# A dense block inside the delta rule, a value block inside attention, an earlier feed-forward tail, and weight buffers divided 4 raw / 8 split

### What is the reference?

```python
qkv = silu(causal_dwconv(concat([gq, gk, gv]), gdn_conv_w))
q, k = l2norm(cq), l2norm(ck)
o = gated_delta_rule(q, k, v, g, beta)          # chunked: a triangular inverse per head
y = sigmoid(gate_fox) * (fox_attention(fq, fk, fv, log_f) @ w_branch_fox) \
  + sigmoid(gate_gdn) * (rmsnorm(o) * silu(gz) @ w_branch_gdn)
h = h + y @ w_out
h = h + (silu(u_gate) * u_val) @ w_down         # up = causal_dwconv(rmsnorm(h) @ w_up)
for i in range(4):                              # mixers: dsa, swa, mla, dsa
    x = x + mixer[i](rms_norm(x))
    x = x + square(relu(rms_norm(x) @ w_up_2)) @ w_down_2
```

### What does the change do?

Four things are done at once. The rings become `RAW` 4 and `SPL` 8; GpSimd's DMA scratch is set to 4096 bytes. In the delta rule the first query block `blk_fqk[0]` is put in eight pieces between the small matmuls, its result is parked in `pts_t`, the splitting of the next block is spread over the levels, the rows for the norms are built inside the last value block, query products and key transposes move into the levels, and the two subtractions of a level become one. In the sliding-window layer the value block is done between the first scores, and its splitting and that of the output block move into the attention core. In the tail of the first feed-forward part the down product waits for the low parts only before its third matmul pair.

```diff
-RAW, SPL = 8, 4
+RAW, SPL = 4, 8
...
-    nc = bacc.Bacc("TRN2", target_bir_lowering=False, num_devices=1)
+    nc = bacc.Bacc("TRN2", target_bir_lowering=False, num_devices=1, dynamic_dma_scratch_size=4096)
...
+            def first_query_block(k):
+                _, c0, _, g = items[blk_fqk[0]]
+                if k == 0:
+                    pe.wait_ge(blk_free(g), g // 2)
+                use(c0 + k // 2, None, [bank(g, t) for t in range(NT)], hTh, hTl, k - k % 2, k == 0, k == KD - 1,
+                    range(k % 2, k % 2 + 1))
...
-            delta_rule_pe(pe, M, transposes, feature_transpose)
-            for m in range(6, 10):
+            delta_rule_pe(pe, M, transposes, feature_transpose, first_query_block)
+            for m in range(7, 10):
                 block_mm(fm_blocks[m])
...
+            dense(0)
+            dense(1)
+            evacuated(pe, blk_gv[1])
+            gate_sums_pe(pe, M)
             decay(0)
+            key_products(0)
+            key_products(1)
             decay(1)
+            dense(2)
             decay(2)
+            first_transposes(0)
+            dense(3)
+            key_products(2)
             decay(3)
+            first_transposes(1)
+            dense(4)
+            key_products(3)
+            dense(5)
+            first_transposes(2)
+            dense(6)
+            dense(7)
+            first_transposes(3)
...
                     if level < 5:
-                        V.tensor_tensor(TTc[:, units(g), :], TTc[:, units(g), :], new_t, ALU.subtract)
-                        last = V.tensor_tensor(TIc[:, units(g), :], TIc[:, units(g), :], new_i, ALU.subtract)
+                        pair = both_inverses[:, :, 4 * W * g:4 * W * (g + 1)]
+                        last = V.tensor_tensor(pair, pair, both_parts(g), ALU.subtract)
...
+                    c = {(4, 1): 0, (4, 3): 1, (5, 1): 2, (6, 1): 3}.get((level, g))
+                    if c is not None:
+                        next_low(c)
...
                 block_mm(q1, within=inside_q1)
-                block_mm(b["v"])
...
                 scores(0)
+                if n % 3 == 1:
+                    value_chunk(0)
                 for i in range(PAIRS + 3):
                     if i + 1 < PAIRS:
                         scores(i + 1)
+                    if n % 3 == 1 and i == 0:
+                        value_chunk(1)
...
                         if lows is not None and k < 2:
-                            pe.wait_ge(ul_done, lows + k)
+                            pe.wait_ge(uh_done, lows + k)
                         use(c + k, j, [acc(2 * t + cb) for t in range(NT)], uTh, uTl, kk,
-                            first and kk == 0, last and kk == 1)
+                            first and kk == 0, last and kk == 1, low_ready=None if lows is None else lows + kk)
```

More of the change, by code:

```diff
@@ L618, in delta_rule_act, with decayed_keys @@
                 last.then_inc(sem("de_done"), 1)
-            silu(4)
+            park()
             upto(act, "bias_out", 16)
             act.wait_ge(sem("g_eg"), 1)
-            for g in range(2):
+            def decayed_keys(g):
                 upto(act, "kt_done", g + 1)
@@ L634, in delta_rule_act @@
                     A_(UTs[part, g % 2, 0:4 * W], up(g % 2)[part, 0:4 * W], ACT.Copy).then_inc(sem("iuc_done"), 1)
-                    if level == 4 and g == 0:
+                    c = {(3, 1): 0, (3, 3): 1, (4, 3): 2, (5, 1): 3}.get((level, g))
+                    if c is not None:
+                        next_high(c)
+                    if (level, g) == (1, 3):
+                        silu(4)
+                    if (level, g) == (4, 0):
                         silu(5)
+                    if level == 4 and 1 <= g < 3:
+                        decayed_keys(g - 1)
                 if level >= 5:
@@ L765, in norm_sums_dve, with delta_rule_dve, next_low, decayed_products @@
             V.tensor_scalar(nr[:, 8 * m:8 * m + 8], acc(3).rearrange("p (n e) -> p n e", e=64)[:, :, 0], EPS, None, ALU.add).then_inc(sem("nr_in"), 1)
[L767 to L773, removed]
+        def delta_rule_dve(dve, V, link, conv_tap, rests):
             def attention_product(g):
                 upto(dve, "qk_done", g + 1)
-                V.tensor_tensor(group(DT, g), acc(g), group(DT, g), ALU.mult).then_inc(sem("at_done"), 1)
+                V.tensor_tensor(group(DT, g), acc(g % 2), group(DT, g), ALU.mult).then_inc(sem("at_done"), 1)
+            def next_low(c):
+                rests(blk_fqk[1], c, c + 1)
+            def decayed_products(g):
+                upto(dve, "kk_done", g + 1)
+                upto(dve, "de_done", 2 * g + 2)
+                V.tensor_tensor(group(DA, g), up(g % 2), group(DA, g), ALU.mult).then_inc(sem("aa_done"), 1)
             def first_inverse(g):
                 upto(dve, "bt_done", g + 1)
-                turned = (up if g < 2 else tpb)(g % 2).rearrange("p (u s) -> p u s", s=P)
+                turned = (up(g) if g < 2 else acc(g)).rearrange("p (u s) -> p u s", s=P)
                 straight = first_b(g).rearrange("p (u s) -> p u s", s=P)
@@ L788, in first_inverse @@
                 last.then_inc(sem("t_upd"), 1)
[L790 to L795, removed]
             upto(dve, "g_eg", 1)
             link(V.scalar_tensor_tensor(nbeg, eg, -1.0, beta[:, 1, :], ALU.mult, ALU.mult))
[L798 to L803, removed]
+            decayed_products(0)
+            conv_tap(4, 1)
+            decayed_products(1)
             first_inverse(0)
+            decayed_products(2)
+            conv_tap(4, 0)
             first_inverse(1)
-            attention_product(0)
-            attention_product(1)
+            decayed_products(3)
             first_inverse(2)
             first_inverse(3)
-            attention_product(2)
-            attention_product(3)
             for level in range(1, 7):
@@ L828, in delta_rule_dve @@
                     last.then_inc(sem("t_upd"), 1)
-                    tap = {(1, 3): 3, (2, 1): 2, (2, 3): 1, (3, 1): 0}.get((level, g))
+                    if level in (1, 3) and g == 3:
+                        attention_product(level - 1)
+                        attention_product(level)
+                    tap = {(1, 3): 3, (2, 1): 2, (3, 0): 1, (3, 2): 0}.get((level, g))
                     if tap is not None:
                         conv_tap(5, tap)
+                    c = {(4, 1): 0, (4, 3): 1, (5, 1): 2, (6, 1): 3}.get((level, g))
+                    if c is not None:
+                        next_low(c)
             for g in range(2):
@@ L1094, in gate_sums_pe, with norm_rows_pe, delta_rule_pe @@
             upto(pe, "gains_done", 2)
-            M(acc(2, 8), tri[:, :], gg[:, 1, :], start=True, stop=True)
-            M(acc(2, 8, 8), sgt[:, :], gg[:, 0, :], start=True, stop=True).then_inc(sem("gc_ps"), 1)
-        def delta_rule_pe(pe, M, transposes, feature_transpose):
+            M(up(0, 8), tri[:, :], gg[:, 1, :], start=True, stop=True)
+            M(up(0)[:, 8:16], sgt[:, :], gg[:, 0, :], start=True, stop=True).then_inc(sem("gc_ps"), 1)
+        def norm_rows_pe(pe, n):
+            upto(pe, "nr_done", n // 2 + 1)
+            if n == 1:
+                upto(pe, "nr_in", 4)
+            if n >= 2:
+                upto(pe, "nn_done", n - 1)
+            for i in range(4):
+                col = 4 * n + i
+                last = pe.transpose(acc(2 + n % 2)[:, i * P:(i + 1) * P], nr[:, col:col + 1].broadcast_to([P, P]),
+                                    ident[:, :])
+            last.then_inc(sem("rb_done"), 1)
+        def delta_rule_pe(pe, M, transposes, feature_transpose, dense):
             cq = slot(CQ).rearrange("p (h s) -> p h s", s=S)
@@ L1107, in decay @@
                 upto(pe, "gs_done", g + 1)
-                if g >= 2:
-                    upto(pe, "de_done", 2 * g - 3)
+                if g == 0:
+                    upto(pe, "nn_done", 8)
+                else:
+                    upto(pe, "de_done", 2 * g - 1)
                 for i in range(4):
                     behind = hid[:, (g % 2) * COLS + i * P:(g % 2) * COLS + (i + 1) * P]
-                    M(acc(2 * (g % 2), P, i * P), tri[:, :], behind, start=True, stop=True)
-                    last = M(acc(2 * (g % 2) + 1, P, i * P), behind, tri[:, :], start=True, stop=True)
+                    M(acc(2, P, i * P), tri[:, :], behind, start=True, stop=True)
+                    last = M(acc(3, P, i * P), behind, tri[:, :], start=True, stop=True)
@@ L1114, in decay, with key_products @@
                 last.then_inc(sem("rr_done"), 1)
-            def norm_rows(n):
-                if n >= 2:
-                    upto(pe, "nn_done", n - 1)
-                for i in range(4):
[L1120 to L1123, removed]
+            def key_products(g):
+                if g == 0:
+                    upto(pe, "gc_done", 1)
+                if g >= 2:
+                    upto(pe, "t_upd", g - 1)
+                for i in range(4):
+                    t, h = uh(4 * g + i)
```

(147 more changed lines are left out.)

86 lines of the change are left out of this document (30 added, 56 removed).

### What did one profiled run look like?

How to read it: one execution, slowest core, us unless ns; L and a number is a source line. 1 busy time by engine, 2 the same in 40 slices (tenths; PEclk the granted TensorE clock), 3 DMA queues, 4 the chain that set the end, 5 groups by cost and what they waited for, 6 DMA issues and landing times.

```text
span 1711.7 us, 26975 instructions
## 1 busy us (share of the span) xinstructions
PE 1643.7 (96%) x9586; PEld 1384.6 (81%) x9586; DVE 1132.8 (66%) x1928; ACT 932.7 (54%) x1590; POOL 218.3 (13%) x260
## 2 busy tenths in 40 slices
PE   7997999999999988999998999998999999899998
PEld 6777988887888876888887788887688888688887
DVE  5666554556777769776567665667866565976564
ACT  5463455644555477654446654448754446765443
POOL 3024520100000008110003000003100000700000
PEclk9998999999999999999999999999999999999999
DMA  8540056546556462566664366643366665246662
GB/s 278 142 136 23 3 162 183 172 136 208 165 172 194 145 196 82 160 187 191 187 186 151 105 184 187 194 148 126 103 206 188 191 195 155 76 150 192 187 195 74
DMA packets 159538, 270.30 MB, mean 158 GB/s; under 512 B 15244, under 2 KB 44379, under 8 KB 159451
## 3 DMA queue, kind: packets, MB, share of 16 engines
q1 hardware_dynamic: 157931, 263.35, 49.9%
q0 software_dynamic: 1504, 5.79, 1.0%
q10 hardware_dynamic: 16, 0.00, 0.0%
HBM read 268.04 MB, written 1.07 MB: 157 GB/s over the span
## 4 chain that ended last, share of the span: by engine, by line
PE 84%; DVE 6%; ACT 5%; POOL 3%; issue 2%; DMA 0%; DVEq 0%; SPq 0%; ACTq 0%; POOLq 0%
PE p_AC L2694 13%; PE p_AC L2696 12%; PE p_AC L2698 12%; PE p_UP L2729 6%; PE p_TP L2729 6%; PE p_UP L2694 5%; PE p_UP L2696 5%; PE p_UP L2698 5%; PE p_TP L2780 4%; PE p_TP L2731 3%; PE p_UP L2731 3%; ACT t_wh L1460 1%; DVE t_wl L2149 1%; PE p_AC L2717 1%; PE p_AC L2715 1%
## 5 line engine op out<-in xcount | busy, mean ns | idle before, releaser
L2149 DVE TENSOR_TENSOR t_wl<-t_raw,t_wh 128x1024 fp32r<-128x1024 f32 (+3 forms) x519 | 605.5, 1173 | 442.1 <-ACT t_wh L1460 439.0
L1460 ACT ACTIVATE t_wh<-t_raw 128x1024 fp32r<-128x1024 f32 (+2 forms) x525 | 528.8, 1015 | 535.5 <-PE p_AC L2698 261.2
L2694 PE MATMUL p_AC<-t_wh,t_uTh 128*128 128x512 f32 (+1 forms) x612 | 190.2, 392 | 3.9 <-DVE t_uTl L2361 1.7
L2696 PE MATMUL p_AC<-t_wl,t_uTh 128*128 128x512 f32 (+1 forms) x612 | 188.9, 390 | 0.0
L2698 PE MATMUL p_AC<-t_wh,t_uTl 128*128 128x512 f32 (+1 forms) x612 | 188.8, 390 | 0.0
L2694 PE MATMUL p_UP<-t_wh,t_hT 128*128 128x512 f32 (+1 forms) x464 | 146.2, 396 | 4.5 <-DVE t_hT L2197 3.3
L2696 PE MATMUL p_UP<-t_wl,t_hT 128*128 128x512 f32 (+1 forms) x464 | 143.5, 391 | 0.0
L2698 PE MATMUL p_UP<-t_wh,t_hT 128*128 128x512 f32 (+1 forms) x464 | 142.8, 389 | 0.0
L2729 PE MATMUL p_UP<-t_hT,t_wh 128*128 128x512 f32 x448 | 141.0, 396 | 0.0
L2729 PE MATMUL p_TP<-t_hT,t_wh 128*128 128x512 f32 x448 | 139.4, 392 | 0.0
L2696 PEld LDWEIGHTS p_AC<-t_wl,t_uTh 128*128 128x128 f32 x612 | 115.1, 188 | 24.4
(11 more groups left out here) (373 smaller groups left out, 2624.7 us busy)
## 6 DMA issues: line engine op xcount, KB each, us to landing
t_raw<-in_w_up SPq DMA_DIRECT2D x128, 512.0 KB, 4.1
t_raw<-in_w_down SPq DMA_DIRECT2D x128, 512.0 KB, 3.9
t_raw<-in_w_in SPq DMA_DIRECT2D x72, 512.0 KB, 3.7
t_raw<-in_w_up SPq DMA_DIRECT2D x88, 256.0 KB, 4.1
t_raw<-in_a_w_in SPq DMA_DIRECT2D x24, 512.0 KB, 3.9
t_raw<-in_w_down SPq DMA_DIRECT2D x44, 256.0 KB, 3.2
t_raw<-in_a_w_out SPq DMA_DIRECT2D x16, 512.0 KB, 3.3
t_raw<-in_b_w_in SPq DMA_DIRECT2D x12, 512.0 KB, 3.8
```

Source lines behind the costliest of these rows:

```text
L1460: A_(wh[:, c % SPL, 0:size(c)], raw[:, c % RAW, 0:size(c)], ACT.Copy).then_inc(high_done, 1)
L2149: V.tensor_tensor(wl[:, c % SPL, 0:n], raw[:, c % RAW, 0:n], wh[:, c % SPL, 0:n].bitcast(F32), ALU.subtract).then_inc(split_done, 1)
L2694: M(outs[t], a_hi[t], w_hi[:, k, :], start=first and k == 0, stop=False)
L2696: M(outs[t], a_hi[t], w_lo[:, k, :], start=False, stop=False)
```

### How fast was the old version?

| what | us |
|---|---|
| median of the runs | 1714.45 |
| the profiled execution, its own time | 1713.7 |
| its span | 1711.7 |
| TensorE (PE) busy | 1643.7 (96%) |
| VectorE (DVE) busy | 1132.8 (66%) |
| ScalarE (ACT) busy | 932.7 (54%) |
| GpSimd (POOL) busy | 218.3 (13%) |
| PE idle before L2694, ended by VectorE's `t_uTl` L2361, in total | 1.7 |

### Did it help?

The edit cost 1.0% of the run time.

| | median us | ratio to before, 95% interval |
|---|---|---|
| before (four executions) | 1714.05 | |
| changed | 1731.08 | 1.0101 [1.0084, 1.0119] |

The change makes the kernel 17 us slower. The profiled execution took 1729.14 us, its span is 1727.2 us (before: 1713.7 and 1711.7). TensorE is busy 1650.2 us, 6.5 us more than before for the same 9586 matmuls, and 9 us more of the span is idle.

The account below looks back on a forecast made before the run. TensorE, busy 96% of the span, was taken to bound the kernel, so only its idle places pay. Terms of 9 + 3 + 1 + 1 = 14 us gave 1700 us, range 1690 to 1708 us.

Parts of the forecast that it names:

- The step that failed: Eight split buffers, in steady state: TensorE waits for no weights, so no gain there; about 1 us only at block boundaries.
- The rival: Raw ring of four starves start and attention stages, 3 us at six places, gaps give 12: 1720 us; slower 0.07.
- The dense block in the delta rule: Delta rule's start: one dense query block fills 7.8 us of TensorE waits and holds the clock, 9 us gained.
- at block boundaries: Eight split buffers loosen VectorE behind ScalarE where blocks meet, worth about 1 us.
- The value block in the attention core: Sliding-window layer: value block of some 5 us moves behind the first scores, VectorE stays the limit, 3 us gained.
- The feed-forward tail: Feed-forward tail: waiting for the high half only gains about 1 us of the 1.7 us wait for low parts.

### Why was the prediction wrong?

Predicted were 1700 us (1690 to 1708); measured were 1731.08 us. The main cause is one loop that the prediction left out: with four raw places in place of eight, a turn of the first feed-forward part's loop takes 20.6 us in place of 17.2 us, 30.5 us over nine turns. With eight raw and four split places put back and everything else of the change kept, the kernel took 1701.72 us, and the loop had its old turn; with the rings changed in the kernel before, and nothing but the scratch and the waits that they need, it took 1740.71 us, and with four raw places alone 1744.48 us.

- *The step that failed: "in steady state TensorE waits for no weights, so nothing there."* That was true of the kernel before, also in this loop (one wait for weights, of 0.2 us), though the only stretch shown for it is of a later, squared feed-forward loop. But it was read with eight raw places. Those places are what makes it true in the first loop: VectorE works in order there, holds the four down chunks through 5.1 us of convolution and the product, and the next loads can go out only when a place is free. With four places all of them are held by the down chunks; the up loads go out at 494.24 us, ScalarE waits 4.3 us in the turn for them to land, VectorE stands idle 3.2 us behind it, and TensorE waits 2.1 us on average for the split down chunks.
- *What would have told.* That TensorE waits for no weights says nothing about half as many places. Nor does a wait of the load queue: it waited for places in this loop before (86 us of the 150 us from 440 us on), but as much in a squared loop that lost nothing (96 us of 152.5). Nor does the time that a place is held, since loads go out as soon as a place is free: before, the first up chunk held its place for 17.1 us (loads from 482.02 us, split at 499.08 us) of a turn of 17.2 us. The order in which places come free would have told. An estimate from the trace before: the two loads of the first up chunk took 3.6 us from the first issue to the last landing (482.02 to 485.62 us) and its copy 1.06 us; if they can go out only when the first down chunk is split, VectorE has but three more down chunks to split meanwhile, 1.8 us, and stands idle for 2.9 us before the first up chunk in each turn, where it stood 1.4 us. Measured were 3.2 us.
- *The rival was named, but put in the wrong places.* The prediction had the ring of four as its strongest way to a slower kernel, 3 us at six places at the start and in the attention stages, 1720 us. Those places did not lose that: the start was faster, the stretches with the later attention layers came out 0.9 to 3.1 us shorter, and only the one behind the first loop lost 2.4 us (why is open: it came out 3.2 us longer with the new rings alone and 0.4 us shorter with four raw and four split places). A squared feed-forward stretch of 152.5 us, with the same four places, took 152.58 against 152.52 us before. VectorE is busy 92.8 of 152.6 us there; in the first loop it is busy 13.57 of 17.25 us, so it has 3.7 us in a turn to spare, and 6.9 us of waits do not fit.
- *The dense block in the delta rule: 9 us forecast.* Up to the loop the kernel gained 11.4 us, but that is two things. With the rings put back, the joined parts gained 6.8 us there. The other 4.7 us came with the eight split places, forecast at 1 us "at block boundaries"; the rings alone gave 5.2 us in that stretch, and four raw places without the eight split ones gave nothing. So the first was sized too large and the second too small. The second has its place as forecast: a wait of TensorE of 2.20 us ahead of the last transposes before the first feed-forward part, for VectorE, is there in every kernel with four split places and gone in every one with eight. The whole of the stretch rests on one execution of each kernel. The gaps were filled as forecast: TensorE's four waits of 1.70, 1.38, 1.39 and 3.35 us at the start of the delta rule gave way to waits of at most 1.00 us, and from 125 to 212 us the mean granted clock rose from 0.94 to 0.98.
- *The value block in the attention core: 3 us forecast, VectorE staying the limit.* Right: the stretch took 261.37 us where it had taken 264.48 us, and 261.55 us with the old rings. In the window of 4 us in which TensorE is busy least there, it is now busy 3.10 us (2.16 before), and VectorE is as full as it was (3.97).
- *The feed-forward tail: 1 us forecast.* Too much: with the old rings the last matmul of the tail began 17.9 us after the last full turn's copy, where it had been 18.3 us. The waits for the low parts (1.7 us) went, but TensorE then waited 0.6 us for the high half and 1.3 us for the splitting of the weights.

The Trainium skill, Perfetto Trace Analysis, section Identifying Performance Opportunities, says that the same gap coming again and again on the engine that should be full can mean too few buffers for the next tile. This case agrees: ten waits of up to 3.4 us for the same tile, 21.3 us in all, are there with four places and but one of 0.2 us with eight. But it is a reading of a trace that already has the gaps; in this loop the trace before the change had none.

### What carries over to other kernels?

A ring of buffers that the busiest engine never waits for may still be what keeps it from waiting: before halving it, go through every loop and ask which chunks hold the places, what the engine that frees them does first, and what work it has left while the next load is on the way; the share of DMA time in one loop doesn't tell. An engine that works in order holds a place through all that stands ahead of the step that frees it, so frees belong early; but splitting the down chunks ahead of the convolution gave back only 12.6 of 30.5 us here, and eight places all of it. When several parts are joined, time them apart: here the 30 us that the loop lost with the rings hid that the joined parts were worth 10.6 us (1701.72 us against 1712.3 us; 13 us were forecast for them).

### What did the runs show of the hardware?

TensorE's clock fell in some turns of the starved loop and not in others. In the changed kernel it fell four times in nine turns, each time behind a wait of TensorE of 2.90 to 3.44 us; it stayed up behind waits of 0.89 to 1.76 us, but also behind one of 3.08 us. With four raw and four split places it fell once in nine turns, though TensorE waited 2.6 to 3.2 us in eight of them. After the wait of 2.90 us, which ended at 514.55 us, the granted clock is 0.73 and then 0.70 on average over windows of 3 us:

```profile
511.00:514.00 3.00, 0.65 (x3) 1.00 0.00 0
514.00:517.00 3.00, 2.45 (x8) 0.73 0.37 107
517.00:520.00 3.00, 3.00 (x11) 0.70 0.93 278
520.00:523.00 3.00, 3.00 (x19) 1.00 1.05 363
```

Two matmuls then took 0.85 us (from 515.71 to 516.56 us in the timeline) where two had taken 0.46 us in the turn before: 1.8 times as long, the lower of the two levels, 1.2 against 2.4 GHz. The Trainium skill, TensorE: Matmul & The Clock Gate, section HAM oscillation, describes loops in which a wait for DMA in every turn drops the clock in every turn; here, with waits for chunks that were loaded late, it dropped in some. The length of a turn did not follow the clock: 20.06 us at a mean of 0.91, 20.44 and 20.50 us at 1.00, and 20.44 and 20.37 us at 1.00 with four raw and four split places.
